# A softmax attention that turns both heads of a pair before it weighs either, and a linear attention whose levels go head by head through halves of the array

**Trace summary.** The page is one execution under the profiler, slowest core; times in us unless marked ns, Lnnn a source line. Parts: engine busy times, 40 slices in busy tenths (PEclk is TensorE's granted clock), DMA queues, the critical chain, the costliest instruction groups (busy, mean ns, idle before and its releaser), DMA issues. The chain is left out here.

```text
span 4086.0 us, 57139 instructions
## 1 busy us (share of the span) xinstructions
PE 3528.2 (86%) x22140; PEld 2992.8 (73%) x22140; DVE 2236.8 (55%) x3214; ACT 1281.2 (31%) x1876; POOL 1163.6 (28%) x564
## 2 busy tenths in 40 slices
PE   5976688999998965889996999798989986987998
PEld 3766577888887754768884888677777775766886
DVE  4669453655655367544555688623666665336334
ACT  4123342221222133432232444422334332223222
POOL 5204002322321222034441333242322221423442
PEclk8978698999998987989997999899999997998998
DMA  4420001223322410023330211121111010212221
GB/s 166 155 96 1 1 3 61 98 93 113 113 96 80 169 62 1 1 90 112 116 130 30 72 62 68 51 89 57 43 37 47 32 48 12 93 62 78 98 98 57
DMA packets 85315, 295.03 MB, mean 72 GB/s; under 512 B 13506, under 2 KB 14082, under 8 KB 84740
## 3 DMA queue, kind: packets, MB, share of 16 engines
q1 hardware_dynamic: 84836, 290.74, 20.3%
q10 hardware_dynamic: 288, 1.60, 0.1%
HBM read 290.21 MB, written 2.10 MB: 72 GB/s over the span
## 5 line engine op out<-in xcount | busy, mean ns | idle before, releaser
L221 POOL TENSOR_TENSOR mlp_slab_lo<-slab,mlp_slab_hi 128x1024 fp32r<-128x1024 f32 x192 | 478.5, 2496 | 870.8 <-ACT mlp_slab_hi L204 870.8
L119 PE MATMUL banks<-mlp_hid_hi,mlp_slab_hi 128*128 128x512 f32 (+1 forms) x1024 | 375.1, 366 | 8.2 <-DVE mlp_hid_lo L1846 8.2
L120 PE MATMUL banks<-mlp_hid_lo,mlp_slab_hi 128*128 128x512 f32 (+1 forms) x1024 | 372.8, 364 | 0.0
L121 PE MATMUL banks<-mlp_hid_hi,mlp_slab_lo 128*128 128x512 f32 (+1 forms) x1024 | 372.5, 364 | 0.0
L204 ACT ACTIVATE mlp_slab_hi<-slab 128x1024 fp32r<-128x1024 f32 x192 | 202.0, 1056 | 530.0 <-PE banks L121 406.4
L1846 DVE TENSOR_TENSOR mlp_hid_lo<-mlp_sq,mlp_hid_hi 128x512 fp32r<-128x512 f32 (+1 forms) x96 | 216.5, 2255 | 118.2 <-ACT mlp_hid_hi L1804 117.8
L119 PE MATMUL banks<-hT_mlp_hi,mlp_slab_hi 128*128 128x512 f32 (+1 forms) x768 | 274.1, 357 | 6.7 <-DVE hT_mlp_lo L618 3.7
L120 PE MATMUL banks<-hT_mlp_lo,mlp_slab_hi 128*128 128x512 f32 (+1 forms) x768 | 273.7, 356 | 0.0
L121 PE MATMUL banks<-hT_mlp_hi,mlp_slab_lo 128*128 128x512 f32 (+1 forms) x768 | 273.0, 355 | 0.0
L119 PEld LDWEIGHTS banks<-mlp_hid_hi,mlp_slab_hi 128*128 128x128 f32 x1024 | 194.2, 190 | 43.0 <-DVE mlp_hid_lo L1846 13.2
L121 PEld LDWEIGHTS banks<-mlp_hid_hi,mlp_slab_lo 128*128 128x128 f32 x1024 | 194.1, 190 | 30.5
(11 more groups left out here) (540 smaller groups left out, 9241.7 us busy)
## 6 DMA issues: line engine op xcount, KB each, us to landing
slab<-in_s_mlp_dram SPq DMA_DIRECT2D x192, 512.0 KB, 3.5
proj_vec_slab<-in_s_vec_proj_dram SPq DMA_DIRECT2D x64, 512.0 KB, 3.6
mlp_vec_slab<-in_s_vec_mlp_dram SPq DMA_DIRECT2D x64, 512.0 KB, 3.5
slab<-in_s_ssm_dram SPq DMA_DIRECT2D x48, 512.0 KB, 3.5
slab<-in_s_gdn_dram SPq DMA_DIRECT2D x48, 512.0 KB, 3.5
slab<-in_s_in_dram SPq DMA_DIRECT2D x32, 512.0 KB, 4.5
slab<-in_s_out_dram SPq DMA_DIRECT2D x24, 512.0 KB, 3.5
slab<-in_s_merge_ssm_dram SPq DMA_DIRECT2D x24, 512.0 KB, 3.5
```

What stands on the lines that cost most here:

```text
L119: nc.tensor.matmul(out, lhs.hi, rhs.hi, start=start, stop=False)
L120: nc.tensor.matmul(out, lhs.hi, rhs.lo, start=False, stop=False)
L121: return nc.tensor.matmul(out, lhs.lo, rhs.hi, start=False, stop=stop)
L221: self.nc.gpsimd.tensor_tensor(pair.lo[:], self.raw[u % slots][:], pair.hi[:].bitcast(F32), ALU.subtract).then_inc(self.split, 1)
```

**Timings so far.**

| | before |
|---|---|
| median of three runs | 4087.8 us (4086.06 to 4088.3) |
| the profiled execution's own time | 4087.82 us |
| its span in the profile | 4086.0 us |
| mean granted TensorE clock | 0.92 of full speed |
| TensorE (PE) busy | 3528.2 us (86%) |
| VectorE (DVE) busy | 2236.8 us (55%) |
| ScalarE (ACT) busy | 1281.2 us (31%) |
| GpSimd (POOL) busy | 1163.6 us (28%) |

**Task.**

```python
def gla_chunk_scan(q, k, v, la, s0, strict):        # chunks of 64 tokens, 4 heads of 64
    ...
    def step(S, inp):
        qc, kc, vc, lc = inp
        b = jnp.cumsum(lc, axis=2)
        o_inter = jnp.einsum('bhid,bhde->bhie', qc * jnp.exp(b), S)
        diff = b[:, :, :, None, :] - b[:, :, None, :, :]
        decay = jnp.exp(jnp.where(mask, diff, -jnp.inf))
        A = jnp.einsum('bhid,bhjd,bhijd->bhij', qc, kc, decay)
        o = o_inter + jnp.einsum('bhij,bhje->bhie', A, vc)
        ...

def gqa_attend(qb, k, v):
    s = jnp.einsum('bqhgd,bkhd->bhgqk', qb, k, preferred_element_type=jnp.float32) * HEAD_DIM ** -0.5
    p = jax.nn.softmax(s, axis=-1)
    return jnp.einsum('bhgqk,bkhd->bqhgd', p.astype(v.dtype), v)

def trunk_layer(...):
    ...
    # latent queries (512 tokens) attend to context and latent keys (768)
    mix = jnp.concatenate([pool_mixer(p, w_pool, s_pool), gla_output(o_gl, gg, g_gla, x.dtype),
                           latent_attention(ql, k_all, v_all)], axis=-1) @ w_out
    ...
    if update_ctx:   # first of the two layers only: context queries (256 tokens) attend to context keys
        mix_c = jnp.concatenate([pool_mixer(pc, w_pool, s_pool), gla_output(o_gc, ggc, g_gla, cx.dtype),
                                 context_attention(qc_, kc_, vc_)], axis=-1) @ w_out
        ...
```

**Patch.** Linear attention: Q no longer has a zero half per head. One product on 128 partitions fills both heads' halves at once. TensorE multiplies head by head, with the 64 rows of that head from F and Q, so there are twice as many matrix products, each of 64 rows and 64 columns instead of 128 rows and 128 columns. A bank now holds one head of up to four tiles, where it held both heads of two tiles; with six tiles a level has four predicated copies (512 and 256 elements per partition, per head) in place of three of 512. The clearing of the query buffer goes.

Softmax attention: TensorE takes both units' transposes, then both value products. ScalarE and VectorE follow: a copy of one unit, the exponential (or the row maximum) of a unit of the next pair, the copy of the other unit. In the first layer the order of the units is two latent pairs, then a context pair, eight times over, where all context pairs came first.

```diff
--- before.py
+++ after.py
@@ -910,6 +910,8 @@
 
 
     nb = C - first
+    parts = [(t, min(4, C - t)) for t in range(first, C, 4)]
+    M = len(parts)
     with Stage(c, name) as st:
         sb, sem = st.sb, st.sem
         wg = sb("wg", [33, 512])
@@ -918,7 +920,7 @@
         qd = sb("qd", [P, 4, TOK])
 
 
-        Q = qd[:].rearrange("p d n -> p (d n)").rearrange("p (b h a t f) -> p b h a t f", b=2, h=2, a=2, f=64)
+        Q = qd[:, 0:2, :].rearrange("p d n -> p (d n)").rearrange("p (b a t f) -> p b a t f", b=2, a=2, f=64)
         r1, r2, r3 = (sb(x, [P, C * 512]) for x in ("r1", "r2", "r3"))
         t0_ = r1[:].rearrange("p (t n) -> p t n", t=C)
         F = r1[:].rearrange("p (b a n) -> p b a n", b=2, a=2)
@@ -957,6 +959,10 @@
             ("pool_loads", "wp_loads", "qk_loads", "wp_cleared", "means", "moved", "mixed", "pooled"))
         qk_squared, qk_summed, qk_root = (sem(n) for n in ("qk_squared", "qk_summed", "qk_root"))
 
+        def filled(lev, j, h):
+
+            return 2 * ((lev - 1) * M + j) + h
+
         def order(d):
             return [0, 1, 2, 3, 4, 5] if d == 0 else [1, 0, 5, 4, 3, 2]
 
@@ -1030,18 +1036,19 @@
                     pe.wait_ge(level_ready, lev + 1)
                     if lev == 1:
                         pe.wait_ge(own_read, nb + 1)
-                    for n in range(nb // 2):
-                        done = (lev - 1) * (nb // 2) + n
-                        if done >= 6:
-                            pe.wait_ge(a_read, done - 4)
-                        for e in range(4):
-                            ch = first + 2 * n + e // 2
-                            last = nc.tensor.matmul(c.ps[:, done % 6, e * P:(e + 1) * P].rearrange("p (h f) -> p h f", h=2),
-                                                    F[:, lev % 2, e % 2, ch * P:(ch + 1) * P], Q[:, lev % 2, :, e % 2, ch, :], start=True, stop=True)
+                    for j, (t0, count) in enumerate(parts):
+                        if filled(lev, j, 1) >= 6:
+                            pe.wait_ge(a_read, filled(lev, j, 1) - 4)
+                        for e in range(2 * count):
+                            ch = t0 + e // 2
+                            for h in range(2):
+                                r = slice(64 * h, 64 * h + 64)
+                                last = nc.tensor.matmul(c.ps[:, filled(lev, j, h) % 6, e * 64:(e + 1) * 64], F[r, lev % 2, e % 2, ch * P:(ch + 1) * P],
+                                                        Q[r, lev % 2, e % 2, ch, :], start=True, stop=True)
                         last.then_inc(a_full, 1)
                     if lev in (3, 6):
                         pool_mix(lev // 3 - 1)
-                pe.wait_ge(a_read, LEVELS * nb + 1)
+                pe.wait_ge(a_read, 4 * LEVELS * M + 1)
 
                 for t in range(C):
                     pe.wait_ge(kd_ready, t + 2)
@@ -1109,7 +1116,7 @@
                     if lev in (5, 8):
                         pool_out(lev // 3 - 1)
 
-                act.wait_ge(a_full, LEVELS * nb + 1)
+                act.wait_ge(a_full, 2 * LEVELS * M + 1)
                 nc.scalar.activation(qd[:], bT[:], ACT.Exp).then_inc(decays, 1)
                 for t in range(C):
                     for dp in range(4):
@@ -1159,7 +1166,6 @@
                 link = Chain(dve, step)
                 nc.vector.memset(wg[:], 0.0).then_inc(cleared, 1)
                 nc.vector.memset(wp[:], 0.0).then_inc(wp_cleared, 1)
-                nc.vector.memset(qd[:], 0.0).then_inc(cleared, 1)
                 heads = lambda t: x[:, t].rearrange("p (h e) -> p h e", e=HD)
 
                 def rotate(t):
@@ -1212,15 +1218,12 @@
                     q_, k_ = blk(c.gqk[:, 0:2, :]), blk(c.gqk[:, 2:4, :])
                     dve.wait_ge(ee, lev + 1)
                     if lev > 2:
-                        dve.wait_ge(a_full, (lev - 2) * (nb // 2) + 1)
+                        dve.wait_ge(a_full, (lev - 2) * M + 1)
                     nc.vector.tensor_tensor(F_[:, :, :, keys], k_[:, :, :, keys], E_[:, :, :, keys], ALU.mult)
-                    for h in range(2):
-                        r = slice(64 * h, 64 * h + 64)
-                        to = Q[r, lev % 2, h, :, first:, :].rearrange("p a t f -> p a (t f)").rearrange("p a (b m) -> p a b m", m=m)
-                        last = nc.vector.tensor_tensor(to, q_[r, :, :, queries], E_[r, :, :, queries], ALU.mult)
-                    last.then_inc(level_ready, 1)
-
-                dve.wait_ge(cleared, 4)
+                    to = Q[:, lev % 2, :, first:, :].rearrange("p a t f -> p a (t f)").rearrange("p a (b m) -> p a b m", m=m)
+                    nc.vector.tensor_tensor(to, q_[:, :, :, queries], E_[:, :, :, queries], ALU.mult).then_inc(level_ready, 1)
+
+                dve.wait_ge(cleared, 3)
                 decayed(1)
                 dve.wait_ge(own_read, nb + 1)
                 for lev in range(1, 2 * LEVELS + 1):
@@ -1229,16 +1232,17 @@
                     d, m = (lev - 1) // LEVELS, 1 << ((lev - 1) % LEVELS)
                     second = lambda x: x.rearrange("p e (b two m) -> p e b two m", two=2, m=m)[:, :, :, 1 - d, :]
                     mask = second((c.mask_f if d == 0 else c.mask_b)[:, (lev - 1) % LEVELS:(lev - 1) % LEVELS + 1, :]).bitcast(U32)
-                    for n in range(nb // 2):
-                        done = (lev - 1) * (nb // 2) + n
-                        dve.wait_ge(a_full, done + 2)
-                        if lev > 1:
-
-                            dve.wait_ge(a_read, done - nb // 2 + 2)
-                        nc.vector.copy_predicated(second(A[:, first + 2 * n:first + 2 * n + 2].rearrange("p t a h f -> p (t a h) f")),
-                                                  mask.to_broadcast([P, 8, 64 // m, m]),
-                                                  c.ps[:, done % 6, :].rearrange("p (e b m) -> p e b m", e=8, m=m)).then_inc(a_read, 1)
-                dve.wait_ge(a_read, LEVELS * nb + 1)
+                    for j, (t0, count) in enumerate(parts):
+                        dve.wait_ge(a_full, (lev - 1) * M + j + 2)
+                        for h in range(2):
+                            n = filled(lev, j, h)
+                            if lev > 1:
+
+                                dve.wait_ge(a_read, n - 2 * M + 2)
+                            nc.vector.copy_predicated(second(A[:, t0:t0 + count, :, h].rearrange("p t a f -> p (t a) f")),
+                                                      mask.to_broadcast([P, 2 * count, 64 // m, m]),
+                                                      c.ps[:, n % 6, 0:128 * count].rearrange("p (e b m) -> p e b m", e=2 * count, m=m)).then_inc(a_read, 1)
+                dve.wait_ge(a_read, 4 * LEVELS * M + 1)
                 dve.wait_ge(decays, 2)
                 for d in range(2):
                     last = nc.vector.tensor_tensor(qd[:, 2 * d:2 * d + 2, :], qd[:, 2 * d:2 * d + 2, :], c.gqk[:, 0:2, :], ALU.mult)
@@ -1292,7 +1296,10 @@
     nc = c.nc
     first = 0 if update_ctx else CTX_TILES
     C = TILES
-    units = [(h, t) for t in range(first, C) for h in range(HEADS_Q)]
+    units = [(h, t) for t in range(CTX_TILES, C) for h in range(HEADS_Q)]
+    if update_ctx:
+        lat, ctx = units, [(h, t) for t in range(CTX_TILES) for h in range(HEADS_Q)]
+        units = [u for n in range(len(ctx) // 2) for u in lat[4 * n:4 * n + 4] + ctx[2 * n:2 * n + 2]]
     prep = [(t, "keys") for t in range(C)] + [(t, "heads") for t in range(first, C)]
     with Stage(c, name) as st:
         sb, sem = st.sb, st.sem
@@ -1348,13 +1355,10 @@
 
                 exp(0)
                 exp(1)
-                for n, (h, t) in enumerate(units):
-                    if n % 2 == 0:
-                        turned_out(n)
+                for n in range(len(units)):
+                    turned_out(n)
                     if n + 2 < len(units):
                         exp(n + 2)
-                    if n % 2:
-                        turned_out(n)
 
             @block.vector
             def _(dve):
@@ -1394,15 +1398,12 @@
                 row_max(0)
                 row_max(1)
                 for n in range(0, len(units), 2):
-                    if n + 2 < len(units):
-                        row_max(n + 2)
-                        row_max(n + 3)
-                    turned_rest(n)
-                    if n:
-                        unit_out(n - 1)
-                    turned_rest(n + 1)
+                    for m in (n, n + 1):
+                        if m + 2 < len(units):
+                            row_max(m + 2)
+                        turned_rest(m)
                     unit_out(n)
-                unit_out(len(units) - 1)
+                    unit_out(n + 1)
 
             @block.tensor
             def _(pe):
@@ -1443,20 +1444,23 @@
                                                 vs[:, s, h // 4, :], start=s == 0, stop=s == keys(t) - 1)
                     last.then_inc(o_full, 1)
 
-                scores(0)
```

(19 more changed lines are left out.)

**Predicted.** VectorE was taken to pace the linear attention levels, and TensorE to lose time waiting in softmax attention. Savings of 22 us (levels), 17 (attention) and 1 (clearing) sum to 40, giving 4048 us, range 4032 to 4066.

**Outcome.** Run time stayed within half a per cent, down by 0.38%.

The changed kernel took 4070.66 us, the median of six runs (4068.68 to 4076.08), against 4087.3 us for the kernel before (six runs on the same chip, 4084.67 to 4088.78). The ratio is 0.9962, with an interval of 0.9949 to 0.9974. The kernel is 16.6 us faster, and its time lies above the predicted range.

A forecast was written before the change was run, and what follows sets the result against it.

The forecast's parts named there:

- Time saved inside the changed stages: Both changed stages, linear attention levels and softmax attention, run between barriers, so time saved there should reach the kernel's end.
- a whole level's time for its products: Linear attention levels: TensorE does twice as many half-size products in two array halves, with a whole level's time for them.
- the estimates of VectorE's work, 12.5 and 9.5: Levels, first and second layer: one 128-partition query product replacing two 64-partition ones saves about 12.5 + 9.5 = 22 us.
- TensorE's wait for VectorE ahead of the transposes: Softmax attention: 16.6 and 10.7 us of waiting for the output of the unit two before, hidden by the new order.
- a new one for ScalarE's copy: Softmax attention: first value product waits for ScalarE's copy, about 0.33 us per pair, 10.6 us over 32 latent pairs.
- Forecast 17 us net: Softmax attention, both layers: 27.3 us of waits saved less 10.6 given back, about 17 us.
- The dropped clearing: Linear attention: no longer clearing the query buffer may give 1 us more.
- The strongest rival that had been named: Attention: ScalarE's copies delay value products 48 us, GpSimd keeps levels' old pace, about 4108 us; slower by over 0.2%: 0.03.

**Why the prediction was wrong.**

**The main cause: TensorE's code moved, and the loop of the first MLP paid for it.** Time saved inside the changed stages was to reach the end. About 15 us of it did not. The change adds 168 products, 672 instructions, to TensorE's code ahead of the first MLP's loop of 1675 instructions. In the changed kernel that loop lies across eight blocks of 256 instructions where it lay across seven, and each of its two jumps back made TensorE stand still, for 3.9 and 4.9 us, and then work at the lower clock for about 6 us: 14.4 us in all. These places are counts from the compiled program. That the place is the cause is shown from both sides. The kernel before, with 160 idle instructions (waits for what has already happened) that put its loop at the same place, got the same two waits (9.1 us in two). The changed kernel with 40 idle instructions that move the loop off that place had none: the stretch from the MLP's first product to the next projection fell from 661.1 us to 643.1, and the kernel took 4062.0 us against 4070.66, idle instructions paid. All five kernels that were tried with a loop over seven blocks took 642.8 to 646.3 us for this stretch, and the kernel before 644.4. That it is the eighth block, and not another property of that one place, was not tested with a second place.

The Trainium skill, in "Runtime: NRT & Kernel Launch", section "Instruction fetch mechanics", says that TensorE's instruction store holds 2048 instructions, refilled in blocks of 256, and that a taken branch to a target outside the window forces a fetch before execution goes on. Eight blocks of 256 are 2048, so by the store's size a jump back over seven blocks finds its target, and the traces agree. A loop over eight would just fit as well, and there the traces do not: 3.9 to 5.0 us at each jump, and some nine instruction packets were fetched at each. The same section gives the window as two pages, and by that the jump of the kernel before, over seven blocks, would wait too; its trace has no such wait, and the measurement decides.

**The levels: TensorE did not have a whole level's time for its products.** The prediction let TensorE do twice as many products of half the size and took them as covered. It had taken the level's length from VectorE and never put a time on TensorE's products. At full clock the two heads' products do run side by side, 0.058 us per record, 2.8 us for the 48 of a level. But with products of 64 rows the granted clock fell to 0.50 of full speed, which is 1.2 of 2.4 GHz, and stayed there while TensorE was busy for 15.00 of 15.00 us. Then a record took 0.108 us and a level 5.2, against the 4.84 that VectorE needs; VectorE waited for TensorE 14 times, 10.6 us in the first layer's levels. That stage brought 5.9 us in place of 12.5. The second layer's brought 7.9 in place of 9.5, with 6.0 us of such waits. With every second level product left out, VectorE waited 0.2 us, and the stages were 12.7 and 11.3 us shorter than before the change. From trace to trace the same level code gave 11.0 to 13.4 us for both layers together, and 24.0 with half the products. So the estimates of VectorE's work, 12.5 and 9.5, held, the second a little low; TensorE withheld the rest. With as many products on 128 rows the clock rose to 1.00, so the low clock goes with products on 64 rows, run two at a time; but that kernel's two heads no longer shared the array and a record took 0.113 us, so it was no faster. Whether it is the rows or the running side by side that goes with the low clock, and why the chip grants less to such products, stays open.

The Trainium skill, in "TensorE: Matmul & The Clock Gate", "Part 1: The HAM clock gate", says that a cold TensorE runs at 1.2 GHz and a sustained busy one at 2.4. The levels after the change do not fit that: an engine without a gap stayed at 0.50. Nor did the busier levels get the higher clock: TensorE was busy for 61.1 of 91.4 us before the change, at 0.87, and for 79.1 of 85.5 after it, at 0.60. The measurement decides. The Trainium skill, in "TensorEngine Tiling (Array Packing)", section "Key Properties", says that tiles run independently and in parallel, and there the rows agree: 0.058 us for 64 rows against 0.113 for 128, both at full clock.

**The attention: right in mechanism and in its sum.** TensorE's wait for VectorE ahead of the transposes was to vanish (27.3 us in both layers) and a new one for ScalarE's copy to give back 10.6. The first went to 0.4 us, and the new wait stands ahead of the value products at 7.6 us in the first layer and 0.5 in the second, where 0.33 us per pair would have been 5.3 in each; that the two come near 10.6 together is partly luck. Forecast 17 us net; the two stages got 7.9 and 8.3 us shorter, 16.2 together, and with the attention part alone the kernel took 4073.21 us, 15.9 less than before. The dropped clearing was put at 1 us; the rest of the linear attention got 1.3 and 1.1 us shorter, though no run took the clearing by itself.

**How the sum closes.** With half of the level products left out, which also puts the loop back to its old place, the kernel saved 42.0 us, where 40 had been forecast for a change without those two costs. In the trace of the changed kernel, which falls 28.3 us short of the forecast (40 - 11.7), the two costs are 16.6 us in the MLP stage and 22 - 13.8 = 8.2 in the levels. The strongest rival that had been named, ScalarE's copies holding up the value products for 48 us, did not come: those waits were 8.1 us. The range, 4032 to 4066, ended 4.7 us too early, because it held no term for a stage outside the change.

What stays open besides the clock: the second layer's levels took from 63.1 to 68.8 us in three kernels that had the same level code, with the granted clock at 0.69 in the fastest and 0.55 or 0.56 in the others, while the first layer's ended between 392.4 and 396.6 us, the other way round. The 2.0 us more in the first output product, and the 2.2 us of the MLP stage that the two jumps do not cover, were not pursued.

**What to carry to other kernels.**

Whoever adds or drops instructions on TensorE ahead of a long loop should look at the loop as well: where its code begins, how many blocks of instructions it spans, and whether "issue" waits stand at its first product. Here 40 idle instructions were worth 8.7 us. To move or drop instructions in place of adding idle ones may be better still; that was not tried. When work moves from one engine to another, take that engine's own duration per item at the lower clock as well as at the higher, and compare it with the pace of the stage: 2.8 us per level looked free, and 5.2 us was the new bottleneck.

**What was unexpected of the hardware.**

- A loop of 1675 TensorE instructions jumped back without a wait from two places where it spans seven blocks of 256 instructions, and waited 3.9 to 5.0 us per jump from one where it spans eight; the lower clock after it made that 7.2 us per pass.
- Products on 64 of the 128 rows, back to back and with no idle time, were granted 0.50 of the clock from 340 to 385 us; as many on 128 rows reached 1.00.
- Two heads' products of 64 rows in the two halves of the array took 0.058 us per record at full clock, half of the 0.113 of 128 rows.
- A wait instruction on TensorE for something that had long happened cost about 0.11 us: with 40, 96 and 160 of them at one place TensorE's pause there was 21.0, 27.0 and 34.2 us, some 16.5 of which pass before the first of them.
- The instruction queue's packets showed the place of the loop: 138 to 143 in every kernel whose loop spanned seven blocks, 157 and 160 in the two where it spanned eight, about nine more packets for each jump.
